# Fourteen adaLN weight products moved from TensorE to VectorE in a fused hybrid encoder layer

## The chip, the cores and the metric

The program runs on all 8 cores of one Trainium2 chip, one sequence of the batch on each; the cores do not talk to each other. The time is device microseconds (us) of the slowest core.

## The reference

Per core: x is (2048, 1024), c is (1024). One layer is a half-step SwiGLU FFN, a pair of attention mixers side by side, and a second half-step FFN. Each of the three sub-layers is wrapped the same way and takes its shift, scale and gate from c:

```python
mod = (silu(c) @ w_ada + b_ada).reshape(9, 1024)      # w_ada: (1024, 9216)
def sandwich(x, y_fn, g_pre, g_post, shift, scale, gate, weight):
    h = rms_norm(x, g_pre) * (1 + scale) + shift
    return x + weight * gate * rms_norm(y_fn(h), g_post)
x = sandwich(x, swiglu1, ..., mod[0], mod[1], mod[2], 0.5)   # FFN width 2816
x = sandwich(x, mixer,   ..., mod[3], mod[4], mod[5], 1.0)
x = sandwich(x, swiglu2, ..., mod[6], mod[7], mod[8], 0.5)
```

The mixer projects h to queries, keys and values, runs a sliding-window attention (group A) and a 9-chunk attention with a learned relative bias (group B), normalises each group and projects back. The bias of group B needs tables: `8 * bias + mask`, as the softmax scale is applied after it. The product with w_ada is a matrix times one vector: 9216 dot products of length 1024.

## The kernel before, in words

The sequence is done in two halves (`hf` 0 and 1) of 1024 rows: 8 tiles of 128 rows in `X` (fp32). Each half runs `gu_phase` (gate and up products of FFN 1), `down_phase` through `down_mix`, `mixer`, `gu_phase` and `down_phase` of FFN 2. All matmuls are bf16.

**Order.** A hand-written list fixes the order on each engine. `Sched.op` (from line 86) appends an instruction to its engine's in-order queue and works out from `reads` and `writes` which semaphores it waits for. Each instruction on VectorE also waits for an earlier one of VectorE whose result it reads or overwrites.

**gu_phase** (lines 609 to 654): step `i` does 8 matmuls for the gate (L635) and 8 for the up part (L638) of one 128x512 block, into PSUM banks that come round every three steps; ScalarE takes the silu (L643) into one of two `SG` buffers, VectorE multiplies (L645). `hooks` puts other work ahead of step `i`; in the first half `hooks_first` gives them (lines 1171 to 1186).

**down_phase** (lines 656 to 683): tile `t` is 44 matmuls (L666, L676) into banks 0 and 1 or 2 and 3, then `post_square` on ScalarE (L560), its root on GpSimd (L484, L486), `post_gate` and `post_add` on VectorE (L568, L592). In `down_mix` (lines 1188 to 1207) follow `front_square` (L495), its root on GpSimd, `front_scale` on VectorE (L502), and `back(1, t - 1, ..)`: 8 transposes on TensorE into banks 4 and 5, emptied by VectorE (L512, 4 instructions) and ScalarE (L509).

**Weights.** `ring_pump` (line 277) issues 1 MB weight loads (2 MB of fp32 in DRAM, made bf16 on the way) on GpSimd's queue, strictly in the order of the list made by `plan_half`; the next one goes out only when its slot is released. There are three slots in `RING` (`NSLOT` = 3), used round robin; at the start also five in `R2`, and slots 8 and 9 (`ADAB`) for six of the adaLN loads.

**adaLN.** w_ada is 18 items `(i, hh)`, i the row of `mod`, hh its half of 512 columns. `ada_mm` (lines 430 to 443) does an item on TensorE: 32 matmuls with a 128x128 weight block and a moving operand of one column (silu(c), `SC`), 4 columns in PSUM bank 7; VectorE adds the bias (L442). Items of rows 0 and 1 are done at the start. `ada_item` does the other fourteen: six (rows 2 to 4) as hooks of the first gu_phase at steps 15, 16, 19, 20, 24, 25, and eight (rows 5 to 8) in `down_mix(0)`, one ahead of each tile's post-norm. `make_gmod(s)` and `make_gg(s)` turn them into the factors of sub-layer s; `make_gg` computes a column on VectorE (L459), transposes it on TensorE (L462), copies it (L464) and stores it to DRAM, from where `load_gg` broadcasts it to 128 partitions (`GG`).

**Tables.** `table_op(ty)` (line 424) finishes a quarter of the bias table `EB` in one VectorE instruction (L425), ahead of tiles 3 to 6 of `down_mix(0)`.

**mixer** (line 685 on): `proj_T` of `("win", 4, 0)` (L711), four `proj_VA` (L740, emptied by VectorE, L745), release of that slot, `front_square` of tile 7, four `proj_V` (L725), with `front_scale` of tile 7 after the first, release of that slot; then the twelve `proj_T` of `("win", 0)`, `("win", 1)`, `("win", 2)`. In the first half, by the round robin, `("win", 4, 0)` takes the slot that item (7, 1) of w_ada frees, `("win", 3, 0)` that of (8, 0), `("win", 0)` that of (8, 1), and `("win", 1)` that of `("win", 4, 0)`. The attention follows.

## Time and profile before

| what | us |
|---|---|
| median of 3 runs | 1365.14 (1364.27 to 1462.91) |
| the profiled execution, its own time | 1369.62 |
| its span, first to last instruction, slowest core (7) | 1367.7 |
| spans of the other cores | 1358.3 to 1364.6 |
| TensorE busy | 1285.5 (94% of the span) |
| VectorE busy | 457.3 (33%) |
| ScalarE busy | 447.7 (33%) |
| GpSimd busy | 188.1 (14%) |

The granted clock of TensorE is a mean of 0.987 to 0.996 over the span on all cores. In the rows, a line says start, duration, engine, line of the kernel, operation, output <- input; the square bracket is the time that the engine sat idle before it and what ended that. A matmul of 512 columns is shown with about 0.38 us from issue to end, but they overlap: one starts every 0.216 us.

### The profile page before, as it was taken

Reading aid. Unit: us, or ns where it says so; the run is one execution under the profiler, and the core shown is the slowest. Engines: PE = TensorE matmul, PEld = TensorE weight load, DVE = VectorE, ACT = ScalarE, POOL = GpSimd, SP = SyncE. Lnnn points to the kernel's source line nnn. Section 1 sums busy time; section 2 is a strip of 40 time slices with the busy share of each in tenths; the row PEclk is TensorE's granted clock in tenths of the full one; section 3 lists DMA queues with packets and bytes.
Section 4 is the critical chain, followed back from the end, with each engine's and each line's share of the span. In section 5 each row is a group of like instructions: output and inputs, shape, how many; then the busy total and the mean of one; then the engine's idle time right before and its main releaser. Section 6 shows DMA issues by size and latency. Waiting matters only on the chain.

```text
span 1367.7 us, 21754 instructions; the slowest of 8 cores (1358.3 to 1367.7 us)
## 1 busy us (share of the span) xinstructions
PE 1285.5 (94%) x7941; PEld 611.2 (45%) x7941; DVE 457.3 (33%) x835; ACT 447.7 (33%) x902; POOL 188.1 (14%) x394
## 2 busy tenths in 40 slices
PE   2799999999989999999999999999998799999997
PEld 1344444554444444444444444444444344444443
DVE  2131122452454454222442122243143445522122
ACT  2241111342656552212341111233465655221110
POOL 3011101120121112101220000111011111200000
PEclk9999999999999999999999999999999999999999
DMA  9998977658243339993558756203542034899111
GB/s 174 173 201 144 169 130 125 113 88 158 47 85 73 69 69 163 169 156 122 170 144 156 126 101 113 38 0 65 91 84 41 2 63 92 146 162 159 43 47 61
DMA packets 32095, 148.24 MB, mean 108 GB/s; under 512 B 3274, under 2 KB 8567, under 8 KB 20344
## 3 DMA queue, kind: packets, MB, share of 16 engines
q0 software_dynamic: 26128, 129.64, 54.1%
q1 hardware_dynamic: 5864, 17.22, 3.5%
q8 instruction: 65, 1.06, 0.3%
q14 instruction: 38, 0.31, 0.1%
...
## 4 chain that ended last, share of the span: by engine, by line
PE 87%; DMA 4%; ACT 3%; DVE 2%; issue 2%; POOL 0%; DVEq 0%; ACTq 0%; POOLq 0%
PE psall L676 21%; PE psall L635 17%; PE psall L638 17%; PE psall L787 10%; PE psall L711 6%; PE psall L981 4%; DMA RING<-w_gu 3%; PE psall L878 3%; PE psall L725 2%; PE psall L916 2%; PE psall L888 1%; PE psall L666 1%; DMA R<-w_ada 1%; PE psall L524 1%; ACT R L894 1%
## 5 line engine op out<-in xcount | busy, mean ns | idle before, releaser
L676 PE MATMUL psall<-R 128*128 128x512 bf16 x1320 | 288.7, 379 | 0.0
L635 PE MATMUL psall<-HT,RING 128*128 128x512 bf16 x928 | 221.5, 382 | 6.0 <-DMA RING<-w_gu 4.9
L645 DVE TENSOR_TENSOR R<-SG,psall 128x512 bf16<-128x512 f32 x136 | 93.4, 687 | 381.3 <-ACT SG L643 357.7
L638 PE MATMUL psall<-HT,RING 128*128 128x512 bf16 x928 | 220.5, 381 | 0.0
L643 ACT ACTIVATE SG<-psall 128x512 f32<-128x512 f32 x136 | 81.2, 597 | 375.9 <-PE psall L638 375.7
L676 PEld LDWEIGHTS psall<-R 128*128 128x128 bf16 x1320 | 128.4, 98 | 151.2
L787 PE MATMUL psall<-HT,RING 128*128 128x512 bf16 x640 | 151.1, 387 | 4.2 <-ACT HT L509 2.4
L635 PEld LDWEIGHTS psall<-HT,RING 128*128 128x128 bf16 x928 | 90.7, 98 | 115.9 <-issue 10.8
L638 PEld LDWEIGHTS psall<-HT,RING 128*128 128x128 bf16 x928 | 91.2, 98 | 110.7 <-issue 3.1
L894 ACT ACTIVATE R<-psall 128x512 bf16<-128x512 f32 x202 | 109.7, 597 | 66.9 <-PE psall L888 50.9
L711 PE MATMUL psall<-HT,RING 128*128 128x512 bf16 x416 | 95.2, 380 | 0.2 <-ACT HT L509 0.2
L560 ACT ACTIVATE SG<-psall 128x1024 bf16<-128x1024 f32 x32 | 32.8, 1024 | 188.7 <-PE psall L676 188.7
L787 PEld LDWEIGHTS psall<-HT,RING 128*128 128x128 bf16 x640 | 60.0, 99 | 75.0 <-issue 18.9
L484 POOL TENSOR_SCALAR ST<-ST 128x1 f32<-128x1 f32 (+1 forms) x108 | 26.3, 244 | 419.8 <-ACT SG L560 184.2
L568 DVE TENSOR_TENSOR XH<-psall,GG 128x1024 f32<-128x1024 f32 x32 | 39.1, 1222 | 133.3 <-ACT SG L560 133.3
L509 ACT ACTIVATE HT<-psall,COLA,GMOD 128x128 bf16<-128x128 bf16 (+1 forms) x180 | 68.7, 464 | 23.3 <-DVE COLA L442 15.3
L285 POOL DMA_DIRECT2D RING<-w_gu x53 | 30.9, 586 | 317.7 <-PE psall L638 225.5
L486 POOL TENSOR_TENSOR ST<-ST,NHALF 128x1 f32<-128x1 f32 (+1 forms) x108 | 69.3, 641 | 16.7 <-POOL ST L484 1.3
L592 DVE SCALAR_TENSOR_TENSOR X<-XH,ST,X 128x1024 f32<-128x1024 f32 x48 | 61.6, 1284 | 10.5 <-DVE XH L568 5.1
L981 PE MATMUL psall<-R,HT 128*128 128x512 bf16 x256 | 61.0, 381 | 0.4 <-DVE HT L970 0.4
L711 PEld LDWEIGHTS psall<-HT,RING 128*128 128x128 bf16 x416 | 38.5, 98 | 45.6 <-issue 2.6
L495 ACT ACTIVATE SG<-X 128x1024 bf16<-128x1024 f32 x40 | 42.2, 1056 | 50.4 <-DVE X L592 48.6
...
## 6 DMA issues: line engine op xcount, KB each, us to landing
RING<-w_gu POOLq DMA_DIRECT2D x53, 1024.0 KB, 9.8
...
R<-w_ada POOLq DMA_DIRECT2D x10, 1024.0 KB, 20.5
RING<-w_in POOLq DMA_DIRECT2D x10, 1024.0 KB, 9.9
RING<-w_ada POOLq DMA_DIRECT2D x8, 1024.0 KB, 9.8
...
R<-w_gu POOLq DMA_DIRECT2D x5, 1024.0 KB, 54.0
...
```

The source lines that it names most:

```text
L486: S.op('pool', lambda e: e.tensor_tensor(out=ST[:, c3:c3 + n], in0=ST[:, c3:c3 + n], in1=NHALF[:, 0:n], op=ALU.pow), reads=k1 + [("nhalf", ...
L509: S.op('act', lambda e: e.activation(out=dst, in_=psrc, func=AF.Identity, bias=sh, scale=GMOD[:, s, k:k + 1]), reads=rd, writes=wkeys, cos ...
L592: S.op('dve', lambda e: e.scalar_tensor_tensor(out=X[:, t, :], in0=XH[:, xb, :], scalar=ST[:, c3:c3 + 1], in1=X[:, t, :], op0=ALU.mult, op ...
L635: e.matmul(PS[bG][:], lhsT=rb[:, k, jj * 128:(jj + 1) * 128], rhs=HT[:, k, tb * 512:(tb + 1) * 512], start=(k == 0), stop=(k == 7))
L638: ins = e.matmul(PS[bU][:], lhsT=rb[:, k, 256 + jj * 128:256 + (jj + 1) * 128], rhs=HT[:, k, tb * 512:(tb + 1) * 512], start=(k == 0), sto ...
L643: S.op('act', (lambda e, bG=bG, sgi=sgi: e.activation(out=SG[:, sgi, :], in_=PS[bG][:], func=AF.Silu)), reads=[ps_key(bG)], writes=[("sg", ...
L645: S.op('dve', (lambda e, bU=bU, sgi=sgi, j=j, tb=tb: e.tensor_tensor(out=AT[:, tb, j, :], in0=SG[:, sgi, :], in1=PS[bU][:], op=ALU.mult)), ...
L676: ins = e.matmul(PS[bk][:], lhsT=AT[:, t // 4, j, (t % 4) * 128:(t % 4 + 1) * 128], rhs=WD[:, j, hh * 512:(hh + 1) * 512], start=(j == 0), ...
L711: ins = e.matmul(PS[bank][:], lhsT=RING[:, slot, k, g * 128:(g + 1) * 128], rhs=HT[:, k, tb * 512:(tb + 1) * 512], start=(k == 0), stop=(k ...
L787: ins = e.matmul(PS[bank][:], lhsT=RING[:, slot, k, part * 256 + jj * 128:part * 256 + (jj + 1) * 128], rhs=HT[:, k, 0:512], start=(k == 0 ...
L894: S.op('act', (lambda e, r=r, pi=pi: e.activation(out=PT[pi], in_=PS[sb_[r]][:], func=AF.Exp, scale=0.125)), reads=[banks[r]], writes=[("p ...
L981: e.matmul(PS[6 + hh][:], lhsT=HT[:, k, m * 128:(m + 1) * 128], rhs=WOUT[:, hh, k, :], start=(k == 0), stop=False)
```

## The change

The fourteen items of rows 2 to 8 are no longer matmuls. The host stores their weights transposed (`w_adat`), so that a slot holds, for each of 128 output columns (partitions), four runs of 1024 weights. `ada_dot` multiplies one run by silu(c), broadcast to all partitions in bf16 (`SCB`, made at the start from a DRAM broadcast of c, `CB0`, by one ScalarE instruction), and sums it, in one `tensor_tensor_reduce` on VectorE; four of them make an item, and one more adds the bias. An item is done in two halves of two products each (`ada_dots`). In the first gu_phase the halves are hooks of steps 15 to 22 and 24 to 27. In `down_mix(0)` item t has its first half ahead of tile t's post-norm and its second between `front_square` and `front_scale` of tile t; the second half of the last item, (8, 1), comes in the mixer, after `front_scale` of tile 7. The slot is released after the fourth product. `make_gg` is split into `gg_col` and a later `gg_row`. The four `table_op` move from the down phase to the mixer, ahead of projections 1, 3, 5 and 7 of the twelve.

```diff
--- before.py
+++ after.py
@@ -170,7 +170,8 @@
 
     x_d = din("x", [SEQ, D]).ap()
     c_d = din("c", [8, 128]).ap()
-    wada_d = din("w_ada", [18, 128, 8, 512]).ap()
+    wada_d = din("w_ada", [4, 128, 8, 512]).ap()
+    wadat_d = din("w_adat", [14, 128, 4096]).ap()
     bada_d = din("b_ada", [72, 128]).ap()
     gpre_d = din("g_pre", [24, 128]).ap()
     gpost_d = din("g_post", [24, 128]).ap()
@@ -213,6 +214,7 @@
     COLA = sb("COLA", [128, 80], F32)
     COLB = sb("COLB", [128, 69], F32)
     MODT = COLA[:, 0:72]
+    ADOT = sb("ADOT", [128, 72], F32)
     GMOD = sb("GMOD", [128, 3, 8], F32)
     IDENT = sb("IDENT", [128, 128], F32)
     IDENTB = sb("IDENTB", [128, 128], BF16)
@@ -232,6 +234,8 @@
     PSB = PSALL[:].bitcast(BF16)
 
     GT = YB[0:8, 0:256].bitcast(F32)
+    SCB = KBP[:, 0:2, :].rearrange("p a b -> p (a b)")
+    CB0 = VBP[:].rearrange("p t e -> p (t e)").bitcast(F32)[:, 0:1024]
     JNK = SG[:].bitcast(BF16)[:, 0, :]
     VECA = R2[0:80, 2048:2176]
     VECB = R2[0:69, 2304:2432]
@@ -332,7 +336,8 @@
             ring_slot.append(slot)
 
         def ada(i, hh, slot=None):
-            add(("ada", i, hh), full(wada_d[2 * i + hh]), slot)
+            n = 2 * i + hh - 4
+            add(("ada", i, hh), lambda slot: (rbuf(slot).rearrange("p k c -> p (k c)"), wadat_d[n]), slot)
 
         for g in range(11):
             if hf == 0 and g in (8, 9):
@@ -388,6 +393,7 @@
         dma_sp(VECB[48:61, :], bqk_d, [("vecb", 2)], ch=("c", 5), regions=("R2",))
         dma_sp(VECB[61:69, :], ggrp_d, [("vecb", 3)], ch=("c", 6), regions=("R2",))
         dma_sp(BROW0, brow_d, [("brow", 0)], ch=("c", 7), regions=("R2",))
+        dma_sp(CB0, c_d.rearrange("a b -> (a b)").partition_broadcast(128), [("cb0",)], ch=("c", 9))
         dma_sp(SINK[:], sinks_d.partition_broadcast(128), [("sink",)], ch=("c", 8))
         S.op('pe', lambda e: e.transpose(out=PS[4][:, 0:80], in_=VECA, identity=IDENT[0:80, 0:80]),
              reads=[("veca", 0), ("veca", 1), ("ident",)], writes=[ps_key(4)], regions=("R2",))
@@ -400,6 +406,7 @@
         S.op('dve', lambda e: e.tensor_copy(out=IDENTB[:], in_=IDENT[:]), reads=[("ident",)], writes=[("identb",)])
         S.op('act', lambda e: e.activation(out=SC[:], in_=COLA[:, 72:80], func=AF.Silu),
              reads=[("cola",)], writes=[("sc",)])
+        S.op('act', lambda e: e.activation(out=SCB, in_=CB0, func=AF.Silu), reads=[("cb0",)], writes=[("scb",)])
         S.op('dve', lambda e: e.memset(EPSC[:], EPS), writes=[("epsc",)])
         S.op('dve', lambda e: e.memset(ONES[:], 0.0), writes=[("ones",)])
         S.op('pool', lambda e: e.memset(NHALF[:], -0.5), writes=[("nhalf",)])
@@ -443,10 +450,22 @@
                                               in1=COLA[:, c0:c0 + 4], op=ALU.add),
              reads=[ps_key(bank), ("cola",)], writes=[("modt", i, hh)])
 
-    def ada_item(i, hh):
+    def ada_dot(i, hh, cc):
         idx = plans[0][("ada", i, hh)]
-        ada_mm(rbuf(ring_slot[idx]), ring_keys(idx), i, hh)
-        ring_release(idx)
+        w = rbuf(ring_slot[idx]).rearrange("p k c -> p (k c)")[:, cc * 1024:(cc + 1) * 1024]
+        c0 = i * 8 + hh * 4 + cc
+        S.op('dve', lambda e: e.tensor_tensor_reduce(
+            out=w, in0=w, in1=SCB, scale=1.0, scalar=0.0, op0=ALU.mult, op1=ALU.add, accum_out=ADOT[:, c0:c0 + 1]),
+            reads=ring_keys(idx) + [("scb",)], writes=ring_keys(idx) + [("adot", c0)])
+        if cc == 3:
+            cs = slice(i * 8 + hh * 4, i * 8 + hh * 4 + 4)
+            S.op('dve', lambda e: e.tensor_tensor(out=MODT[:, cs], in0=ADOT[:, cs], in1=COLA[:, cs], op=ALU.add),
+                 reads=[("adot", c0 - q) for q in range(4)] + [("cola",)], writes=[("modt", i, hh)])
+            ring_release(idx)
+
+    def ada_dots(i, hh, half):
+        for cc in (2 * half, 2 * half + 1):
+            ada_dot(i, hh, cc)
 
     def make_gmod(s):
         S.op('dve', lambda e: e.scalar_tensor_tensor(out=GMOD[:, s, :], in0=MODT[:, (3 * s + 1) * 8:(3 * s + 1) * 8 + 8],
@@ -454,14 +473,16 @@
                                                      op0=ALU.add, op1=ALU.mult),
              reads=[("modt", 3 * s + 1, 0), ("modt", 3 * s + 1, 1), ("colb",)], writes=[("gmod", s)])
 
-    def make_gg(s, wgt):
+    def gg_col(s, wgt):
         gi = 3 * s + 2
         S.op('dve', lambda e: e.scalar_tensor_tensor(out=GC[:], in0=MODT[:, gi * 8:gi * 8 + 8], scalar=wgt,
                                                      in1=COLB[:, 24 + 8 * s:32 + 8 * s], op0=ALU.mult, op1=ALU.mult),
              reads=[("modt", gi, 0), ("modt", gi, 1), ("colb",)], writes=[("gc",)])
-        S.op('pe', lambda e: e.transpose(out=PS[7][0:8, 0:128], in_=GC[:], identity=IDENT[:]),
-             reads=[("gc",), ("ident",)], writes=[ps_key(7)])
-        S.op('dve', lambda e: e.tensor_copy(out=GT, in_=PS[7][0:8, 0:128]), reads=[ps_key(7)], writes=[("yb", 0)])
+
+    def gg_row(s, bank):
+        S.op('pe', lambda e: e.transpose(out=PS[bank][0:8, 0:128], in_=GC[:], identity=IDENT[:]),
+             reads=[("gc",), ("ident",)], writes=[ps_key(bank)])
+        S.op('dve', lambda e: e.tensor_copy(out=GT, in_=PS[bank][0:8, 0:128]), reads=[ps_key(bank)], writes=[("yb", 0)])
         dma_sp(ggd[s], GT, [("ggd", s)], reads=[("yb", 0)], ch=("ggd", s))
 
     def load_gg(s):
@@ -761,12 +782,19 @@
             proj_V(("win", 3, 0), t, (1, 6, 7, 0)[t])
             if t == 0:
                 front_scale(X[:, 7, :], [("X", 7)], 1, f7)
+                if hf == 0:
+                    ada_dots(8, 1, 1)
+                    gg_col(2, 0.5)
         ring_release(plan[("win", 3, 0)])
         n = 0
         for tag, dst3, b0, name in trio:
             for g in range(4):
                 if tag == ("win", 1) and g == 2:
                     back(1, 7, 1, 4)
+                if hf == 0 and tag == ("win", 1) and g == 0:
+                    gg_row(2, 5)
+                if hf == 0 and n in (1, 3, 5, 7):
+                    table_op(n // 2)
                 proj_T(tag, g, dst3, g, b0 + g, name, 0, (2, 3, 1, 0)[n % 4])
                 n += 1
         S.restart()
@@ -1164,7 +1192,8 @@
                 (KBP[:], KBT[:, :, 512:1024], [("KBT", j, 1) for j in range(4)]),
                 (VAP[:], VA[:, 4:8, :], [("VA", t) for t in range(4, 8)] + [("vaones",)]),
                 (VBP[:], VB[:, 4:8, :], [("VB", t) for t in range(4, 8)] + [("vbones",)]))):
-            dma_sp(dst, src, [("kvp", i)], reads=keys, ch=("kv", i), regions=("R2",))
+            dma_sp(dst, src, [("kvp", i)] + {1: [("scb",)], 3: [("cb0",)]}.get(i, []), reads=keys, ch=("kv", i),
+                   regions=("R2",))
 
     wd_late = {7: [8], 8: [9], 9: [10]}
 
@@ -1174,34 +1203,38 @@
                 front(X[:, t, :], [("X", t)], t % 4 % 3)
 
         def gates():
-            make_gg(0, 0.5)
+            gg_row(0, 7)
             load_gg(0)
         a = {9: [lambda: fronts((4, 5))], 10: [lambda: fronts((6,))],
              11: [lambda: wd_piece(0, 10), lambda: back(0, 4, 0, 6), lambda: fronts((7,))],
              12: [lambda: back(0, 5, 1, 6), lambda: back(0, 6, 2, 6)], 13: [lambda: back(0, 7, 0, 6)]}
-        for n, i in enumerate((15, 16, 19, 20, 24, 25)):
-            a.setdefault(i, []).append(lambda n=n: ada_item(2 + n // 2, n % 2))
-        a[17] = [gates]
-        a[26] = [lambda: make_gmod(1)]
+        for n, i in enumerate((15, 17, 19, 21, 24, 26)):
+            for half in range(2):
+                a.setdefault(i + half, []).append(lambda n=n, half=half: ada_dots(2 + n // 2, n % 2, half))
+        a[18].append(lambda: gg_col(0, 0.5))
+        a[20].append(gates)
+        a[27].append(lambda: make_gmod(1))
         return a
 
     def down_mix(hf):
         def before(t):
             if hf != 0:
                 return
-            ada_item(5 + t // 2, t % 2)
-            if t == 1:
-                make_gg(1, 1.0)
-            if t == 5:
+            ada_dots(5 + t // 2, t % 2, 0)
+            if t == 3:
+                gg_row(1, 7)
+            if t == 6:
                 make_gmod(2)
-            if t == 7:
-                make_gg(2, 0.5)
-            if 3 <= t < 7:
-                table_op(t - 3)
 
         def after(t):
             if t < TPH - 1:
-                front(X[:, t, :], [("X", t)], t % 2)
+                c3 = front_square(X[:, t, :], [("X", t)])
+            if hf == 0 and t < 7:
+                ada_dots(5 + t // 2, t % 2, 1)
+                if t == 1:
+                    gg_col(1, 1.0)
+            if t < TPH - 1:
+                front_scale(X[:, t, :], [("X", t)], t % 2, c3)
             if t >= 1:
                 back(1, t - 1, (t - 1) % 2, 4)
         down_phase(hf, False, before, after)
@@ -1284,6 +1317,7 @@
         def _(e):
             run_engine(e, 'sp')
     es.close()
+    mybir.codegen_inst_isa_subclasses(nc)
     return nc
 
 _NC_CACHE = {}
@@ -1317,8 +1351,10 @@
     def down(a):
         return np.ascontiguousarray(f(inp[a])[0].reshape(11, 2, 128, 1024).transpose(0, 2, 1, 3))
 
+    w_ada = f(inp["w_ada"])[0]
+    w_adat = np.ascontiguousarray(w_ada[:, 2048:].reshape(D, 14, 4, 128).transpose(1, 3, 2, 0)).reshape(14, 128, 4096)
     shared = {
-        "w_ada": cols(f(inp["w_ada"])[0], 512), "b_ada": f(inp["b_ada"])[0].reshape(72, 128),
+        "w_ada": cols(w_ada[:, 0:2048], 512), "w_adat": w_adat, "b_ada": f(inp["b_ada"])[0].reshape(72, 128),
         "g_pre": np.ascontiguousarray(g_pre), "g_post": np.ascontiguousarray(g_post),
         "w_gu1": gu("w_gate1", "w_up1"), "w_gu2": gu("w_gate2", "w_up2"),
         "w_down1": down("w_down1"), "w_down2": down("w_down2"),
```

## Rows read from the trace of the kernel before

**Rows 1.** The page, part 4: chain that ended last, by engine

```profile
PE 87%; DMA 4%; ACT 3%; DVE 2%; issue 2%; POOL 0%; DVEq 0%; ACTq 0%; POOLq 0%
```

**Rows 2.** Timeline of TensorE in the first down projection: start us, us, engine line op

```profile
225.57 0.94 PE L437 MATMUL psall<-SC,RING 128*128 128x1 bf16 x32
...
226.38 9.66 PE L676 MATMUL psall<-R 128*128 128x512 bf16 x44
...
237.50 0.27 PE L462 MATMUL psall<-IDENT,GC 128*8 128x128 f32 x1 [0.69 <-DVE GC L459]
```

**Rows 3.** Timeline of the first FFN's gate and up products

```profile
117.13 0.69 DVE L645 TENSOR_TENSOR R<-SG,psall 128x512 bf16<-128x512 f32 x1 [3.49 <-ACT SG L643]
...
118.04 0.27 PE L462 MATMUL psall<-IDENT,GC 128*8 128x128 f32 x1 [1.78 <-DVE GC L459]
...
149.66 0.94 PE L437 MATMUL psall<-SC,R 128*128 128x1 bf16 x32 [1.06 <-DMA R<-w_ada]
```

**Rows 4.** Chain of waits in order of time, down projection of the second half: start us, us

```profile
887.46 9.50 PE psall L676 x44
...
897.40 9.50 PE psall L676 x44
```

**Rows 5.** Timeline of one tile of the first down projection, VectorE and GpSimd

```profile
291.65 1.22 DVE L425 SCALAR_TENSOR_TENSOR EB<-EB,MASK 128x1024 bf16<-128x1024 bf16 x1
...
292.78 1.22 DVE L568 TENSOR_TENSOR XH<-psall,GG 128x1024 f32<-128x1024 f32 x1
...
294.18 1.29 DVE L592 SCALAR_TENSOR_TENSOR X<-XH,ST,X 128x1024 f32<-128x1024 f32 x1 [0.18 <-DVE XH L568]
...
296.87 0.22 POOL L484 TENSOR_SCALAR ST<-ST 128x1 f32<-128x1 f32 x1 [3.21 <-ACT SG L495]
...
297.92 0.75 DVE L502 TENSOR_SCALAR XH<-X,ST 128x1024 bf16<-128x1024 f32 x1 [2.44 <-POOL ST L486]
...
298.58 1.09 DVE L512 TENSOR_SCALAR HT<-psall,GMOD,COLA 128x128 bf16<-128x128 bf16 x4
```

**Rows 6.** Timeline of VectorE and GpSimd side by side

```profile
86.02 0.77 DVE L502 TENSOR_SCALAR XH<-X,ST 128x1024 bf16<-128x1024 f32 x1 [0.90 <-POOL ST L486]
...
86.06 0.77 POOL L484 TENSOR_SCALAR ST<-ST 128x1 f32<-128x1 f32 x1
```

**Rows 7.** DMA issues at 109, 126, 292 and 302 us; last column: issue to landing

```profile
R<-w_ada POOLq DMA_DIRECT2D x1, 1024.0 KB, 10.5
...
R<-w_ada POOLq DMA_DIRECT2D x1, 1024.0 KB, 17.5
...
RING<-w_in POOLq DMA_DIRECT2D x1, 1024.0 KB, 9.3
...
RING<-w_in POOLq DMA_DIRECT2D x1, 1024.0 KB, 12.3
```

**Rows 8.** Timeline around the start of the mixer, first half, then second half

```profile
301.27 0.94 PE L437 MATMUL psall<-SC,RING 128*128 128x1 bf16 x32
...
307.51 1.89 PE L725 MATMUL psall<-RING,HT 128*128 128x512 bf16 x8
...
315.27 1.03 PE L711 MATMUL psall<-HT,RING 128*128 128x512 bf16 x4
...
936.56 0.61 PE L524 MATMUL psall<-IDENTB,XH 128*128 128x128 bf16 x8
...
943.33 0.75 DVE L502 TENSOR_SCALAR XH<-X,ST 128x1024 bf16<-128x1024 f32 x1 [0.74 <-POOL ST L486]
```

**Rows 9.** Chain of waits in order of time, start of the kernel

```profile
6.00 39.24 DMA RING<-w_gu
...
45.59 3.57 PE psall L635 x8
```

**Rows 10.** Busy time of each stretch; third number from the end is the granted clock

```profile
95.00:98.00 3.00, 3.00 (x13) 1.35 (x12) 1.10 (x4) 1.50 (x4) 0.00 (x0) 0.50 1.01 153
```

**Rows 11.** The page, part 3: the queue of SyncE's transfers

```profile
q1 hardware_dynamic: 5864, 17.22, 3.5%
```

## The prediction

> **What bounds the kernel now.** I read the page first. TensorE is busy 94% of the span, and part 4 puts 87% of the chain that ended last on it [rows 1]. So a microsecond on TensorE's queue, or a wait there, is worth a microsecond almost anywhere; the other engines count only where TensorE comes to wait for them. Next I read TensorE's timeline where the moved work stands. Of an item's 32 one-column matmuls the row shows 0.94 us, but the next work starts 0.81 us after them (225.57 to 226.38), and that is the price in the queue [rows 2]. Beside it stand waits that belong to the moved work: 0.69 us for the column of `make_gg` [rows 2], 1.78 us for the same in the first FFN and 1.06 us for a late w_ada load [rows 3]. Where no adaLN work stands, in the second half, a tile of the down phase takes 9.94 us, 9.50 of it matmuls [rows 4].
>
> **TensorE, what goes.** First FFN: six items at 0.81 are 4.9; the waits of 1.78 and 1.06 go too, as `gg_row` comes two steps after `gg_col`, and no matmul waits for a w_ada load any more: 7.7. The transposes of `gg_row` stay. Down phase, tiles 0 to 6: seven items 5.7, and one wait of 0.69: 6.4. Sum -14.1. The eighth item and the last `make_gg` lie behind the last tile and are counted with the mixer.
>
> **VectorE in the down phase.** 56 products of 128x1024 bf16 appear, four per tile. No such instruction is in the trace. Nearest is `table_op`, two bf16 inputs of the same size: 1.22 us, with the next instruction 1.13 us after its start; one that waits for its forerunner on VectorE starts 0.18 us after its end, so 1.40 apart [rows 5]. The four products write the same slot keys, so each waits for the one before. Bounds: 0.4 (the instruction with one input and 1024 elements takes 0.75, and half of that) to 2.5 (twice `table_op`); I take 1.22. VectorE's round per tile is then gate 1.40, add 1.20, products 1.40 + 1.40 + 1.40 + 1.13, bias add about 0.1, scale 0.67, four evacuations 1.02 [rows 5]: 9.7 us of TensorE's 9.94 [rows 4]. It fits with 0.2 to spare. Before, VectorE idled there, for 2.44 us ahead of the scale alone [rows 5]. What gives way if it doesn't fit: the evacuations of `back` end about 1 us before TensorE needs bank 4 again, so the first microsecond of lag costs nothing and every further one is TensorE's.
>
> Something that makes it not fit is in the trace: GpSimd's add of 0.22 us [rows 5] took 0.77 when it started with VectorE's L502, and both ended together [rows 6]. GpSimd's two root instructions (L484, L486) now fall among the second pair of products, and `front_scale` waits for them. If they wait for one product, the scale comes some 0.7 us later, the round is 10.4, and 7 tiles lose 0.45 each, less the free 1 us: 2.2. I take 1.5; bounds 0 and 5 (products of 1.4 and that wait).
>
> [...]
>
> **First FFN: the ring.** A step is 16 matmuls at 0.216 (9.50 / 44), 3.45 us. VectorE has its multiply of 0.69 [rows 3] and now two products, 2.5: 3.2 of 3.45, so it keeps up but can't catch up. Before, an item's slot came free at its matmuls, at steps 15, 16, 19, 20; now after its second half, in steps 16, 18, 20, 22. The loads that take these slots are wanted at steps 19, 21, 24, 26, which leaves 7 to 11 us, and such a load lands after 10.5 us when the queue is empty and 17.5 when it isn't [rows 7]. So VectorE waits for loads, with its multiplies behind it in the queue. TensorE is covered by its three pairs of banks, about two steps (6.9 us); behind that it waits too. Lags of 3 to 8 us against that cover: I take 1.3, bounds 0 and 5. GpSimd's queue behind these loads (gate/up weights 8 to 10, the first pieces of w_down) goes out up to 10 us later; these are wanted at step 32 and later, and in the next phase.
>
> **Start of the mixer.** This is the dear part. The slot of item (8, 1) is also that of `("win", 0)`, and is now released only after the fourth product, behind `front_scale` of tile 7. With T the end of the last tile's matmuls, the second half's mixer shows when that scale ends: T = 936.56, scale 943.33 + 0.75, so T + 7.5 [rows 8]. Two products bring T + 10.1. Then comes the load: 9.3 us in an empty queue, 12.3 beside the GG broadcast [rows 7]; the broadcast goes out shortly before, so 11: T + 21.1, bounds 19.4 and 22.5. Before, the first matmul on that slot started at T + 14.0 (301.27 to 315.27), the eighth item included [rows 8]. It would be ready at T + 14.3 now: `("win", 3, 0)` is held back in the same way (slot free 7.1 us after tile 6, landed 9.3 later, so T + 6.5) and the four V products take 7.8 (307.51 to 315.27) [rows 8]. Cost against before: +7.1, bounds 5.4 and 8.5; TensorE stands idle for nearly 7 us. `("win", 1)` leaves right behind `("win", 0)` and is needed 7 us after it, so it is in time. The table operations fall between projections where VectorE has over 2 us free per projection; if not, a bank is a microsecond late and four are in use: 0.
>
> **The clock behind that wait.** At the start, after a wait of nearly 5 us, eight matmuls took 3.57 us [rows 9], where eight at 0.216 take 1.73. [...] So a wait of 7 us may cost once more 1.8; bounds 0 and 3.
>
> **The prologue.** It is bound by transfers: the chain waits 39.24 us for w_gu [rows 9]. `CB0` adds 0.52 MB ahead of them. SyncE's queue moved 17.22 MB in 3.5% of the span [rows 11], 0.36 MB per us: 1.5 us; bounds 0.5 and 3.4 (the 153 GB/s of the stretch at 95 us [rows 10]). ScalarE waits for `CB0` in front of the first squares, maybe 5 us, but TensorE waits there for w_ada and w_gu anyway; without this cover the 5 us would be lost.
>
> **The sum.** -14.1 + 1.5 (VectorE) + 1.3 (ring) + 7.1 (mixer) + 1.8 (clock) + 1.5 (prologue) = -0.9 us, on the profiled execution's 1369.62 (its span of 1367.7 and 1.9 around it): 1368.7. The median of the runs, 1365.14, is 4.5 lower, so 1364.2. With all terms at their best, -14.1 + 5.4 + 0.5 = -8.2, 1357; at their worst, -14.1 + 5 + 5 + 8.5 + 3 + 3.4 = +10.8, 1376. A change of over 2% (27 us) is about what a measurement of this kernel can tell from none.
>
> **Rivals.**
> - *VectorE becomes the bound of the down phase* (slower than before). Place: the seven tiles; price: 4 x (d - 1.28) us per tile, d a product's length, 1.28 being where the round fills 9.94. It decides from d = 1.40: there 28 x (d - 1.28) less the free 1 us is 2.4, the 1.5 of the sum and the 0.9 of gain. At d = 1.5 it is 6.2, less the free 1 us, in place of the 1.5: +3.7, and the mixer's release another 1.6 later: 1369.5. At d = 2.3 a tile takes 14, 29 us in all, and the first FFN adds some 18: 1410. For it: no row shows the instruction, and ScalarE's summing form has a second instruction behind it. [...]
> - *The products are short*, near 0.7 us. VectorE then never lags and catches up in the first FFN, the release comes 1 us earlier and the load in a calm queue: -14.1 + 5.4 + 1.8 + 1.5 = -5.4, 1359.7; with the clock kept 1358. For it: both inputs are bf16. Against: so were `table_op`'s, and it took 1.22. [...]
> - *The ring in the first FFN is the dear part*: the last load lands 18 us after its issue, with the multiplies of two steps behind it. TensorE then waits 6 or 7 us there, in place of 1.3: 1369.5. For it: 17.5 in rows 7. Against: part of those 17.5 was queueing behind loads that now go out at other times.
>
> **How the numbers follow.** Forecast 0.5; VectorE the bound 0.2 (0.04 of it with products of over 2 us); short products 0.2; the ring 0.1. The range takes the forecast's bounds and the near cases, 1355 to 1375; about a tenth and a half lies outside it. The near cases of both signs lie within 2%; slower by more needs the slow product: 0.05. Faster by more would need 27 us, and only 14 are there: 0.01. Same: 0.94. The forecast's own range is 1360 to 1369.
>
> **What would show it.** Right: no L437 between 100 and 302 us; tiles 0 to 6 of the first down phase about 10.0 to 10.3 us apart; products of 1.2 us; one wait of TensorE of 5 to 8 us for RING<-w_in at the first projection on `("win", 0)`, at a lower clock after it; short waits for VectorE's multiply near steps 27 to 29; first w_gu matmul 1 to 3 us later than 45.59. Wrong: tiles over 10.7 us apart (VectorE the bound); no wait for w_in, which would make the change worth over 8 us; or a wait of over 3 us in the first FFN.

## The result and the profile after

| what | before | after |
|---|---|---|
| median of the runs made side by side, us (10 of each) | 1364.28 | 1370.33 |
| ratio after / before, 95% interval | | 1.004 (1.003 to 1.0051) |
| the profiled execution, its own time | 1369.62 | 1370.27 |
| spans of its cores | 1358.3 to 1367.7 | 1358.4 to 1368.6 |
| slowest core, median over the runs (before: those of the experiments) | 1362.9 | 1368.5 |
| mean of the eight cores, median over the runs (the same) | 1359.7 | 1363.4 |
| TensorE busy | 1285.5 | 1263.3 |
| VectorE busy | 457.3 | 523.8 |

The change costs 6 us, 0.4%, where 1364.2 was forecast, 0.9 below the 1365.14 of before. That is inside the stated range, but the forecast was a small gain and the measurement is a loss: the interval excludes no change. The profiled execution of before was a long one: a second one took 1363.95 (first experiment), and its first FFN 1.5 us less. Some executions of most kernels ran in a slower state; the medians of the times count them, which moves none by more than 0.3 us, and the ratios, means and slowest cores leave them out.

First the page of after, part 1, and the line of part 4 that answers to [rows 1]:

```profile
PE 1263.3 (92%) x7352; PEld 598.4 (44%) x7493; DVE 523.8 (38%) x947; ACT 448.6 (33%) x903; POOL 203.7 (15%) x394
...
PE 79%; DMA 6%; DVE 5%; issue 4%; ACT 3%; POOL 1%; DVEq 0%; ACTq 0%; POOLq 0%
```

TensorE has lost 22 us of work and the span has not shrunk. What it lost on the chain (87% to 79%) VectorE, DMA and issue have taken. The 14 items were 14 x 0.81 = 11.3 us of its queue; the busy sum counts each at 0.94, and some records of other matmuls are missing (L697 shows 1292 for its 1320 weight loads), so it overstates the gain; the two pages are also of different cores (7 before, 2 after).

The spans of the cores, with the mean granted clock:

```profile
core 0: 1358.9 us, clock 0.995
core 1: 1367.7 us, clock 0.987
core 2: 1368.6 us, clock 0.988
core 3: 1358.8 us, clock 0.994
core 4: 1362.7 us, clock 0.993
core 5: 1358.4 us, clock 0.994
core 6: 1366.7 us, clock 0.990
core 7: 1360.3 us, clock 0.989
```

All cores run one program on data of one size, and still three of them are 8 to 10 us behind three others in this execution. The metric takes the last.

I cut each core's timeline at the first TensorE instruction of each stage and took the mean over the eight cores. "Before" is the second profile of before, which is a usual run; the last column is core 2 of after.

| stage, us | before | after | difference | after, core 2 |
|---|---|---|---|---|
| start to the first w_gu matmul | 45.2 | 49.1 | +3.9 | 49.6 |
| first FFN, gate and up | 167.6 | 162.3 | -5.3 | 164.5 |
| down phase to the first mixer projection | 87.4 | 80.7 | -6.7 | 80.7 |
| from there to the first V product | 4.0 | 6.7 | +2.8 | 6.7 |
| V products, to the first matmul on `("win", 0)` | 7.8 | 13.8 | +6.0 | 15.3 |
| rest of the first half's mixer | 225.9 | 227.9 | +2.0 | 227.9 |
| everything after it | 821.6 | 822.3 | +0.7 | 824 |

So the gain came (12.0 us in the two stages that held the items), and 15.4 went out again, 8.8 of it at the start of the mixer (item (8, 1) and the last `make_gg`, 1.5 us, stood ahead of that cut before and are among the 6.7). Of the +6 us, 3.7 are in the mean of the cores and 1.9 in the distance of the slowest from that mean (3.2 before, 5.1 after). The last row, +0.7, is no more than this stage varies: it takes 821.6 to 822.9 over all the kernels that were profiled.

The products, by form, part of the groups by line of after, core 2 (busy us, mean ns of one | idle before, releaser):

```profile
L457 DVE CUSTOM_DVE_ANT_0 RING<-RING,KBP 128x1024 bf16<-128x1024 bf16 x32 | 39.1, 1221 | 2.3
L457 DVE CUSTOM_DVE_ANT_0 R<-R,KBP 128x1024 bf16<-128x1024 bf16 x24 | 29.4, 1223 | 13.4 <-DMA R<-w_adat 11.7
```

The price is that of `table_op` [rows 5]. The idle time of the second line is new: VectorE waits 11.7 us for loads of w_adat in the first FFN, where before TensorE waited 1.06 for w_ada [rows 3].

A tile of the down phase, timeline of VectorE and GpSimd, core 2 of after, answering to [rows 5]:

```profile
226.56 1.28 DVE L613 SCALAR_TENSOR_TENSOR X<-XH,ST,X 128x1024 f32<-128x1024 f32 x1 [0.19 <-DVE XH L589]
227.77 1.22 DVE L457 CUSTOM_DVE_ANT_0 RING<-RING,KBP 128x1024 bf16<-128x1024 bf16 x1
228.91 0.08 DVE L457 DVE_READ_ACCUMULATOR2_ANT ADOT<- 128x1 f32 x1
229.14 1.23 DVE L457 CUSTOM_DVE_ANT_0 RING<-RING,KBP 128x1024 bf16<-128x1024 bf16 x1
229.25 1.19 POOL L505 TENSOR_SCALAR ST<-ST 128x1 f32<-128x1 f32 x1 [3.17 <-ACT SG L516]
...
230.59 0.57 POOL L507 TENSOR_TENSOR ST<-ST,NHALF 128x1 f32<-128x1 f32 x1
...
231.26 0.75 DVE L523 TENSOR_SCALAR XH<-X,ST 128x1024 bf16<-128x1024 f32 x1 [0.62 <-POOL ST L507]
```

Products start 1.37 apart: 1.22 and a second instruction of 0.08 that reads the sum. GpSimd's first root instruction, 0.22 us before [rows 5], is issued just behind the start of a product and takes 1.19; both end at 230.4. VectorE's scale then waits 0.62 for the root. VectorE's round is 10.29 us (for example from one `post_add` at 267.11 to the next at 277.39), and TensorE shows it only from tile 3 on:

```profile
243.04 0.61 PE L545 MATMUL psall<-IDENTB,XH 128*128 128x128 bf16 x8
...
253.09 0.61 PE L545 MATMUL psall<-IDENTB,XH 128*128 128x128 bf16 x8
...
263.42 0.61 PE L545 MATMUL psall<-IDENTB,XH 128*128 128x128 bf16 x8 [0.23 <-DVE HT L533]
```

The last line is 10.33 after the one above it, that one 10.05 after the first; a tile without adaLN work takes 9.94 [rows 4].

The start of the mixer, from the timelines of TensorE, VectorE and GpSimd, answering to [rows 8] (core 2; the last matmul of tile 7 ends at T = 294.11):

```profile
301.55 2.63 PE L746 MATMUL psall<-RING,HT 128*128 128x512 bf16 x7 [2.84 <-DVE R L766]
...
303.83 1.23 DVE L457 CUSTOM_DVE_ANT_0 RING<-RING,KBP 128x1024 bf16<-128x1024 bf16 x1
...
305.61 1.16 POOL L289 DMA_DIRECT2D RING<-w_in  x2 [3.92 <-DVE GC L478]
```

```profile
305.61 11.05 DMA RING<-w_in
...
316.80 6.03 PE psall L732 x14
```

The second fence is the chain of waits. The last product ends at T + 11, the load of `("win", 0)` goes out at T + 11.5, lands 11.05 later, and TensorE, done with V at T + 16.8, stands 5.85 us. The last half microsecond before the load goes out is the bias add and `gg_col`, behind which its row puts it (DVE GC). All eight cores have this wait, of 3.3 to 5.85 us, 4.9 in the mean. Its next 14 matmuls take 6.03, 0.43 each, twice the 0.216 of a calm stretch. The engines' windows give the granted clock (third figure from the end; then DMA share and GB/s), 0.53 of full first, 1.00 after:

```profile
317.00:323.00 6.00, 5.95 (x15) 2.17 (x15) 1.88 (x2) 0.00 (x0) 0.00 (x0) 0.53 1.02 172
323.00:340.00 17.00, 16.95 (x85) 7.95 (x85) 8.26 (x13) 4.83 (x9) 0.00 (x0) 1.00 0.95 163
```

### The profile page after: what moved, and what is told of

Same layout as the page of the kernel before. It is cut to its first block, busy times and chain, and to the rows that moved or that the text cites. A ratio compares the mean times of both kernels' runs of the same rounds, so it can differ in the third digit from the quotient of the medians.

```text
span 1368.6 us, 20855 instructions; the slowest of 8 cores (1358.4 to 1368.6 us)
## 1 busy us (share of the span) xinstructions
PE 1263.3 (92%) x7352; PEld 598.4 (44%) x7493; DVE 523.8 (38%) x947; ACT 448.6 (33%) x903; POOL 203.7 (15%) x394
## 3 DMA queue, kind: packets, MB, share of 16 engines
q1 hardware_dynamic: 6008, 17.74, 3.7%
## 4 chain that ended last, share of the span: by engine, by line
PE 79%; DMA 6%; DVE 5%; issue 4%; ACT 3%; POOL 1%; DVEq 0%; ACTq 0%; POOLq 0%
PE psall L697 18%; PE psall L656 16%; PE psall L659 15%; PE psall L815 9%; PE psall L732 6%; PE psall L1009 4%; DMA RING<-w_gu 3%; PE psall L906 2%; DMA R<-w_adat 2%; PE psall L944 2%; PE psall L916 1%; PE psall L687 1%; PE psall L746 1%; PE psall L545 1%; ACT R L922 1%
## 5 line engine op out<-in xcount | busy, mean ns | idle before, releaser
L697 PE MATMUL psall<-R 128*128 128x512 bf16 x1292 | 286.0, 379 | 1.5
L656 PE MATMUL psall<-HT,RING 128*128 128x512 bf16 x907 | 218.6, 381 | 8.9 <-DMA RING<-w_gu 6.8
L659 PE MATMUL psall<-HT,RING 128*128 128x512 bf16 x912 | 217.9, 379 | 0.9
L697 PEld LDWEIGHTS psall<-R 128*128 128x128 bf16 x1320 | 128.4, 98 | 151.5
L815 PE MATMUL psall<-HT,RING 128*128 128x512 bf16 x620 | 144.5, 379 | 5.6 <-ACT HT L530 2.6
L656 PEld LDWEIGHTS psall<-HT,RING 128*128 128x128 bf16 x928 | 90.8, 98 | 117.7 <-issue 10.1
L505 POOL TENSOR_SCALAR ST<-ST 128x1 f32<-128x1 f32 (+1 forms) x108 | 35.7, 330 | 458.7 <-ACT SG L581 209.7
L732 PE MATMUL psall<-HT,RING 128*128 128x512 bf16 x404 | 96.7, 388 | 7.1 <-DMA RING<-w_in 5.8
L581 ACT ACTIVATE SG<-psall 128x1024 bf16<-128x1024 f32 x32 | 32.8, 1024 | 183.1 <-PE psall L697 183.1
```

The source lines that it names most:

```text
L656: e.matmul(PS[bG][:], lhsT=rb[:, k, jj * 128:(jj + 1) * 128], rhs=HT[:, k, tb * 512:(tb + 1) * 512], start=(k == 0), stop=(k == 7))
L659: ins = e.matmul(PS[bU][:], lhsT=rb[:, k, 256 + jj * 128:256 + (jj + 1) * 128], rhs=HT[:, k, tb * 512:(tb + 1) * 512], start=(k == 0), sto ...
L697: ins = e.matmul(PS[bk][:], lhsT=AT[:, t // 4, j, (t % 4) * 128:(t % 4 + 1) * 128], rhs=WD[:, j, hh * 512:(hh + 1) * 512], start=(j == 0), ...
L732: ins = e.matmul(PS[bank][:], lhsT=RING[:, slot, k, g * 128:(g + 1) * 128], rhs=HT[:, k, tb * 512:(tb + 1) * 512], start=(k == 0), stop=(k ...
L815: ins = e.matmul(PS[bank][:], lhsT=RING[:, slot, k, part * 256 + jj * 128:part * 256 + (jj + 1) * 128], rhs=HT[:, k, 0:512], start=(k == 0 ...
```

## The experiments

Ratios are to the kernel before on the same chip, with their 95% interval. "Mean" is that of the eight cores, "slowest" the slowest core, each a median over the runs (before 1359.7 and 1362.9; after 1363.4 and 1368.5). Differences to after are between medians of different series and good to about 1 us. "Lost to the clock" is a sum over stretches of 3 to 5 us, in each TensorE's busy time times the share of full speed that was not granted, as a mean over the cores.

**1. The kernel before, again.** No edit.

> The kernel before once more, for a second profile to set the changed kernel's beside. The changed kernel's profile differs from that of before mostly at four places, as means over the eight cores: first w_gu matmul 3.6 us later, first FFN 6.8 us shorter, down phase 6.8 us shorter, start of the mixer up to the first projection on win 0 8.8 us longer. Together that is nearly zero, yet the measured difference of the medians is 6 us. If the first profile of before was a long one (its 1369.62 against a median of 1364.28), this one should be about 1364, and the missing microseconds should show at one or more of these places. If not, it is 1368 or more again.

1363.95 us; the cores 1356.9 to 1362.4. The first profile of before is 5.7 us longer, 1.5 of it in the first FFN and the rest spread over later stages and cores. The 1.5 is the clock: in the first FFN the first profile loses 2.4 us to it and the second 0.8. Absolute terms taken from it are a little high; the waits in the first FFN, from which a term of the prediction was made, are the same in both.

**2. The last two items on TensorE.** What holds back `("win", 3, 0)` and `("win", 0)` goes; twelve items stay on VectorE.

```diff
+ON_PE = [(8, 0), (8, 1)]
...
     def ada_dots(i, hh, half):
+        if (i, hh) in ON_PE:
+            if half == 0:
+                ada_item(i, hh)
+            return
```

> The changed kernel with the last two items, (8, 0) and (8, 1), as matmuls on TensorE again; all the rest stays on VectorE. Theory: the dear part is the late release of the slot that win 0 takes. From the first projection of the mixer to the first on win 0 it should take about 12 us again in place of 20.5, with no wait for a w_in load, against 2 x 0.81 + 0.7 us more in the down phase: 5 to 7 us less than the changed kernel, 1364 or below. Rival: the wait only moves, to win 1 or into the attention (whose order is fixed and partly waits for ScalarE), or the loss sits in VectorE's busy down phase: then 2 us less at most, 1368 or more.

1359.6 us, ratio 0.9969 (0.9957 to 0.998): 10.7 below after for two items of fourteen. V comes 4.57 us after the first projection and `("win", 0)` 7.84 after V, as before. TensorE pays 0.9 us more in the down phase (81.6). The start of the mixer is the dear part, and the change without it is a gain. Two things went here together, the late release and eight products of VectorE; experiments 8 and 10 take them apart. The tables, which this kernel has in the mixer, cost nothing there that can be seen: the rest of the mixer takes 226.2 us here, and 225.9 and 225.5 in experiments 7 and 11, against 225.9 before.

**3. The broadcast of c later.** Its DMA waits for the first gate step, and the silu is a hook of step 14.

```diff
-        dma_sp(CB0, c_d.rearrange("a b -> (a b)").partition_broadcast(128), [("cb0",)], ch=("c", 9))
...
+    def c_load():
+        dma_sp(CB0, c_d.rearrange("a b -> (a b)").partition_broadcast(128), [("cb0",)], reads=[("AT", 0, 0)], ch=("c", 9))
...
+        a = {2: [c_load], 14: [c_silu], 9: [lambda: fronts((4, 5))],
```

> The changed kernel with the broadcast of c and its silu moved from the start into the first FFN (load ahead of step 2, silu ahead of step 14). Theory: the broadcast stands in front of the weight loads that bound the start, and costs 3 to 4 us there, more than the 1.5 that its bytes are worth: first w_gu matmul back near 45.5 us in place of 49, 3 us less in all, 1367. Rival: the first matmul is as late, because its loads vary from run to run, or the same bytes cost as much a little later: 1370, no change.

1369.66, ratio 1.0039 (1.0025 to 1.0054): no different from after. The start is back at 45.3, but the first FFN is 4.2 us longer (166.6). Timeline of TensorE, core 2:

```profile
85.62 1.89 PE L654 MATMUL psall<-HT,R 128*128 128x512 bf16 x8 [3.35 <-DVE XH L521]
```

A wait of 3.35 us near 85 us, where core 2 of after waits 0.72. The profile puts it down to VectorE on this core and two others, and to the load itself on five (2.9 to 4.4 us), as on core 4, where after has no wait:

```profile
85.49 1.89 PE L654 MATMUL psall<-HT,R 128*128 128x512 bf16 x8 [3.56 <-DMA R<-w_gu]
```

The DMA engines have no slack there: on core 2 of before, of after and of this run their share is 0.98 to 1.08 in every stretch of 5 to 14 us from 6 to 100 us. So the bytes cost as much at this later place as at the start.

**4. The broadcast alone, in the kernel before.** Only the DMA into `CB0` and the silu into `SCB` are added; nothing reads them.

> The kernel before, with only the broadcast of c and its silu added at the start; its result is not used. Theory (the prologue term is the broadcast): first w_gu matmul 3 to 4 us later than in before, and 3 to 4 us more in all, 1367.5 to 1368. Rival (it is something else of the change): within 1 us of before.

1366.83, ratio 1.002 (1.001 to 1.003): 2.0 us by the medians and 2.7 by the ratio. The first w_gu matmul starts at 48.2 instead of 45.2. Chain of waits, core 3:

```profile
6.00 42.91 DMA RING<-w_gu
49.26 3.29 PE psall L639 x8
```

The wait for w_gu is 42.91 us, where it was 39.24 [rows 9] (and 38.29 and 39.49 on this core in the two profiles of before). It is the load that is late and not ScalarE's silu, since TensorE is released by RING.

**5. The same broadcast made on the chip.** c is read as one row of 4 KB, two matmuls with a matrix of ones spread its silu over the partitions, ScalarE copies it.

```diff
-        dma_sp(CB0, c_d.rearrange("a b -> (a b)").partition_broadcast(128), [("cb0",)], ch=("c", 9))
+        dma_sp(CB0[0:1, :], c_d.rearrange("(o a) b -> o (a b)", o=1), [("cb0",)], ch=("c", 9))
...
+            S.op('pe', lambda e, b=b: e.matmul(PS[6 + b][:], lhsT=ONES[:, :], rhs=SCB[:, b * 512:(b + 1) * 512],
+                                               start=True, stop=True),
```

> The changed kernel with silu(c) taken from one row of 4 KB and spread to 128 partitions by two matmuls with a block of ones and one ScalarE copy, ahead of step 4 of the first FFN, in place of the broadcast of 0.52 MB. Theory: in the run with the late broadcast the bytes cost the same again near step 10, since the queues are full until about 100 us; without the bytes both places are free. First w_gu matmul near 45.4 us, no new wait near 86 us, 3 us less than the changed kernel: 1367. Rival: the earlier start only meets the other weight loads earlier, and the first FFN grows by what the start gained: 1370.

1367.5, ratio 1.0024 (1.0014 to 1.0034): 2.8 us better than after. The start is at 45.5, a gain of 3.6; the first FFN is 164.1 instead of 162.3, so half of the start's gain is lost there. A longer wait behind the loads of w_adat is only a small part of it: TensorE waits 2.3 us for VectorE's multiplies against 2.2 in after, mean of the cores. All its waits of that stage together are 0.6 longer, the two new matmuls take 0.43, and 0.5 more is lost to the clock; 0.3 stays open.

**6. The first two items on TensorE.** Slots that the ring wants first are free as early as before.

> The changed kernel with items (2, 0) and (2, 1), the first two of the first FFN, as matmuls on TensorE again, so that their two slots come free at steps 15 and 17. Theory: the waits of VectorE for later w_adat loads (up to 7.3 us) and of TensorE behind them (0.8 to 3.6 us by core) come from the late release; they shrink to under 1 us, most on the cores that had them longest, so that the slowest core gains 2 us net of 2 x 0.81: 1368. Rival: these loads are late because the queue is full, whatever the release: then 1.6 us more, 1372.

1366.13, ratio 1.0012 (1.0002 to 1.0021). Between 100 and 212 us TensorE has no wait at all, on any of the eight cores; in after it waits 1.1 to 3.5 us there, 2.15 in the mean. The mean of the cores is 1361.1, 2.3 below after, but the slowest is 1364.2, 4.3 below: the distance between the two falls from 5.1 to 3.1. The same two places in after, timeline of TensorE, core 2 and then core 0:

```profile
153.49 1.89 PE L656 MATMUL psall<-HT,R 128*128 128x512 bf16 x7 [1.88 <-DVE R L666]
...
162.00 1.89 PE L656 MATMUL psall<-HT,R 128*128 128x512 bf16 x8 [1.41 <-DVE R L666]
```

```profile
150.22 1.89 PE L656 MATMUL psall<-HT,R 128*128 128x512 bf16 x8 [0.82 <-DVE R L666]
...
157.80 1.89 PE L656 MATMUL psall<-HT,R 128*128 128x512 bf16 x8 [0.48 <-DVE R L666]
```

VectorE's multiply is late by a load, and how late differs by core: 3.3 us in all on core 2, 1.3 on core 0. Behind it on core 2 stood this wait of VectorE:

```profile
150.14 1.23 DVE L457 CUSTOM_DVE_ANT_0 R<-R,KBP 128x1024 bf16<-128x1024 bf16 x1 [7.32 <-DMA R<-w_adat]
```

**7. Experiments 2 and 5 together.**

> Items (8, 0) and (8, 1) on TensorE together with the spreading of c by two matmuls. Theory (the two losses are independent and add up): 1359.6 less 2 to 3, 1357, which is 0.5% under before. Rival: the start's gain is given back in the first FFN, where VectorE then waits longer for the w_adat loads: 1359.5.

1358.53, ratio 0.9952 (0.9937 to 0.9967). 1.1 us below experiment 2, where experiment 5 alone gave 2.8; the first FFN (165.1, against 163.6 in experiment 2) takes back 1.5 of the 2.5 that the start gave.

**8. Short products.** Each product goes over 512 of its 1024 weights; the other half of every one of the fourteen items' sums is left out.

```diff
-        w = rbuf(ring_slot[idx]).rearrange("p k c -> p (k c)")[:, cc * 1024:(cc + 1) * 1024]
+        w = rbuf(ring_slot[idx]).rearrange("p k c -> p (k c)")[:, cc * 1024:cc * 1024 + 512]
```

> The changed kernel with products over 512 of the 1024 weights, so each of the fourteen items is only half summed; all waits, loads and releases stay. It tells VectorE's time from the order of the slots. Theory: VectorE's load makes the down phase 1.3 us and the way to the first V projection 2.7 us longer, and the release of win 0's slot later by that lag of 2.6 and two half products, 1.1: down phase 79.5 us, first V projection back at 4.0 after the first projection, the wait for the w_in load about 2 to 3 us in place of 6; about 6 us less in all, 1364. Rival (the order of the slots alone makes the wait): the wait stays over 5 us, 1368.

1364.1, ratio 0.9996 (0.9985 to 1.0007). Products take 0.69 us, the down phase is 79.2, no more than eight tiles at their own 9.94 [rows 4], so VectorE no longer lags, and V comes 0.9 us sooner. The wait for `("win", 0)` stays. Core 4, timeline of GpSimd and TensorE:

```profile
300.72 1.16 POOL L289 DMA_DIRECT2D RING<-w_in  x2 [2.85 <-DVE GC L478]
...
311.59 8.60 PE L732 MATMUL psall<-HT,RING 128*128 128x512 bf16 x28 [6.78 <-DMA RING<-w_in]
```

The load goes out at T + 9.4 (T is 291.3 on this core) where it was T + 11.5, but V ends earlier by more, and TensorE waits 6.78 us (2.5 to 6.9 over the cores). The length of the product is not what makes this wait; the place of the release behind tile 7's root and scale is left, and experiment 10 moves it. What the length makes is the lag: 1.5 us in the down phase, 1.5 from the first projection to `("win", 0)` (19.1 against 20.5), and less waiting of TensorE for late multiplies in the first FFN (0.8 against 2.15). The slowest core is 4.0 above the mean in place of 5.1. The time is 6.2 below after.

**9. Four items on TensorE, ten on VectorE, c by TensorE** (experiments 2, 5 and 6 together).

```diff
+ON_PE = [(2, 0), (2, 1), (8, 0), (8, 1)]
```

> Items (2, 0), (2, 1), (8, 0) and (8, 1) on TensorE, ten on VectorE, c spread by two matmuls. Theory: the three repairs are independent. The waits of the first FFN go as they did with the first two items alone, which took 4 us off the slowest core and 2 off the mean of the cores; on top of 1358.5 that is 1355, and the slowest core should lie no more than 3.5 us above the mean of the eight. Rival: with the start repaired the w_adat loads are late whatever the release: 1358 to 1360.

**1355.69**, ratio 0.9938 (0.9925 to 0.995): 8.6 us below before, 14.6 below after, and the best of all. Cores:

```profile
core 0: 1353.1 us, clock 0.992
core 1: 1350.3 us, clock 0.994
core 2: 1349.1 us, clock 0.996
```

The mean is 1351.3 and the slowest 1354.0, 2.7 apart. TensorE waits nowhere between 100 and 214 us, on any core.

**10. Order alone.** All fourteen items stay on VectorE; only the second half of (8, 1) comes before tile 7's post-norm instead of behind its scale.

```diff
             ada_dots(5 + t // 2, t % 2, 0)
+            if t == 7:
+                ada_dots(8, 1, 1)
+                gg_col(2, 0.5)
...
-                if hf == 0:
-                    ada_dots(8, 1, 1)
-                    gg_col(2, 0.5)
```

> The changed kernel with the second half of item (8, 1) ahead of the post-norm of tile 7, in place of behind its front_scale. All fourteen items stay on VectorE, and its work is the same; only the order differs. Theory: the place of the release makes the wait. The slot comes free 5 to 6 us earlier, while the V projections start up to 2.6 us later, since VectorE's casts stand behind the two products: the first projection on win 0 comes 17 to 18 us after the first projection of the mixer in place of 20.5, with at most 1 us of wait for the load: 3 us less than the changed kernel, plus some clock kept, 1366. Rival (VectorE's load is what counts, and the order only moves it): 1370.

1364.69, ratio 1.0001 (0.9992 to 1.0011): 5.6 us below after, by moving two statements. Core 5, timeline of TensorE:

```profile
303.76 3.57 PE L746 MATMUL psall<-RING,HT 128*128 128x512 bf16 x8 [5.62 <-DVE R L766]
```

Now V waits, for VectorE's casts behind the products, and the load is under way meanwhile. From the first projection to `("win", 0)` it is 19.3 us against 20.5, a gain of only 1.2; the rest of that mixer is 224.7 against 227.9. V's own matmuls run slow behind their wait, as the row shows (eight in 3.57 us, as at the start of the kernel [rows 9]). The stage behind gives 3.1 more, and that is the clock: TensorE loses 1.1 us to it there, where after loses 4.4. The first FFN was 1.5 longer in this execution, 1.0 of it lost to the clock.

**11. Only the first FFN's six items on VectorE**, c by TensorE.

> Only the six items of the first FFN on VectorE, the eight of the down phase on TensorE as in before, c spread by two matmuls, tables in the mixer. It gives the worth of the first FFN's half of the move. From the profiles the first FFN is 3.5 to 5 us shorter than in before when it is entered as early as in before; the one wait for the late GC column at tile 7 and the eight items stay: 1360 to 1361. Rival (the gain lies in the down phase, and the first FFN's is eaten by its own waits and their spread over the cores): 1363.5 or more.

1361.42, ratio 0.9978 (0.9968 to 0.9988). Against experiment 7 (1358.53) the six items of the down phase that experiment 7 has on VectorE too are worth 2.9 us in the time; the stage itself shows 4.6 (86.2 against 81.6), 0.77 for each, so nearly nothing of an item's 0.81 is lost to VectorE there.

The stages of all of them, us, mean of the eight cores of the profiled execution:

| kernel | start | first FFN | down | to V | V to win 0 | mixer |
|---|---|---|---|---|---|---|
| before, again | 45.2 | 167.6 | 87.4 | 4.0 | 7.8 | 225.9 |
| after | 49.1 | 162.3 | 80.7 | 6.7 | 13.8 | 227.9 |
| 2, last two on TensorE | 48.1 | 163.6 | 81.6 | 4.6 | 7.8 | 226.2 |
| 3, c later | 45.3 | 166.6 | 80.7 | 7.0 | 13.4 | 226.9 |
| 4, c alone | 48.2 | 167.4 | 87.4 | 4.0 | 8.0 | 225.6 |
| 5, c by TensorE | 45.5 | 164.1 | 80.7 | 7.0 | 13.3 | 227.3 |
| 6, first two on TensorE | 48.6 | 161.3 | 80.7 | 7.7 | 12.7 | 227.0 |
| 7, 2 and 5 | 45.7 | 165.1 | 81.6 | 4.9 | 7.9 | 225.9 |
| 8, short products | 48.6 | 161.7 | 79.2 | 5.9 | 13.2 | 228.1 |
| 9, 2, 5 and 6 | 46.1 | 162.7 | 81.6 | 4.6 | 7.8 | 226.6 |
| 10, order alone | 48.5 | 163.9 | 80.7 | 9.6 | 9.7 | 224.7 |
| 11, first FFN alone | 45.3 | 164.5 | 86.2 | 4.6 | 7.8 | 225.5 |

The start moves in two groups, 45.2 to 46.1 without the broadcast and 48.1 to 49.1 with it. V to `("win", 0)` moves in two: 7.8 to 8.0 where (8, 1) is on TensorE, 12.7 and more where its release is behind the scale. The first FFN moves by 1 to 2 us without an edit to it (162.3, 163.6 and 163.9 in after and experiments 2 and 10), and most of that is the clock: 0.8, 1.8 and 1.8 us are lost to it there.

## Why the prediction was wrong, and what it had right

The sum came to 0.9 us less than before, and 6 us more was measured. The step that failed most is the prologue, whose bytes were priced at the mean rate of a queue over the whole span: 1.5 us for what measured 3.9. The second is one that the sum does not have: it takes all cores as equal, and the slowest moved 1.9 us further from the mean. The third is the first FFN, where the waits came out larger and the gain smaller than written, 1.1 us together. The first alone turns the sign, -0.9 + 2.4 = +1.5. The mechanism of the mixer, the largest cost, was right. That 1370 lies inside the range of 1355 to 1375 is owed to its width; it is outside the forecast's own 1360 to 1369.

Measured against the second profile of before, means of the cores, in the prediction's own stretches (T is the end of tile 7's matmuls; it lies 0.7 us ahead of the first projection in after and 2.2 in before):

| term | forecast | measured | shown by |
|---|---|---|---|
| prologue | +1.5 | +3.9 | stages; experiment 4 alone gives +3.0 |
| first FFN, TensorE's part and the ring | -7.7 + 1.3 = -6.4 | -5.3 | stages |
| down phase to T | -6.4 + 1.5 = -4.9 | -5.2 | 80.7 - 0.7 against 87.4 - 2.2 |
| T to `("win", 0)` | +7.1 | +7.2; core 2 +8.7 | 6.7 + 13.8 + 0.7 = 21.2 against 14.0 |
| clock behind it | +1.8 | +2.0 (1.3 to 2.4) | mixer stage, 227.9 against 225.9, 226.6 in experiment 9 and 225.5 in 11; lost to the clock 4.4 against 1.8 |
| everything later | 0 | +0.7 | stages |
| sum | -0.9 | +3.3 | |
| slowest core above the mean | 0 | +1.9 | runs |

The sum of the profiles is 0.4 below the 3.7 of the runs, and the slowest core's span leaves 0.4 of the 6 us of the time; these two are not explained.

**Right:** TensorE's gain in the down phase, VectorE's lag and, above all, the mixer. The prediction called it the dear part and priced it at 7.1 in a wait of TensorE for RING<-w_in; the mean is 7.2; the wait is 5.85 on core 2 and 4.9 in the mean, where nearly 7 was written. Experiment 2 takes it out, with eight products, and the time falls by 10.7; experiment 10 moves the release alone and gets 5.6. Small parts of it were off and cancel: V was late at T + 7.4, not T + 6.5, on core 2 since VectorE's four casts (L766) stood behind the lagging products (so on four cores; on the other four the wait of 2.7 to 3.7 us is for w_in, as the prediction had it), and the load went out at T + 11.5 for T + 10.1, because the scale of tile 7 ended at T + 8.4 for T + 7.5 and the bias add and `gg_col` come before the issue. The load on a fast core landed sooner than 11: on core 0 8.5 us after its issue, against 11.1 on core 2. Product length (1.22), GpSimd behind the second pair of products, tiles 10.0 to 10.4 apart and late multiplies in the first FFN were as written.

GpSimd's root took as long as a product, as the prediction supposed from [rows 6]: its 0.22 us became 1.19, and it ended with the product. The 2.2 us that the prediction's arithmetic makes of such a wait was too dear, as the round came to 10.29 us and not 10.4; with the long root there, the down phase lost 1.2 (80.7 against eight times 9.94), or 1.5 against the short products.

For the product `table_op` was the right row: 1.22 us there [rows 5], and the summing form took 1221 ns for the same 1024 elements and 0.08 us for reading the sum. ScalarE's summing form has such a second instruction too, of 0.19 us (L495 `ACTIVATION_READ_ACCUMULATOR` in the trace of before, 40 of them, mean 191 ns).

**Wrong, first: the prologue.** "SyncE's queue moved 17.22 MB in 3.5% of the span [rows 11], 0.36 MB per us: 1.5 us". The share is one of 16 engines' packet time in a whole span, most of it calm; at the start the engines are full of weights (a share of 1.01 to 1.04 on core 2 of before, 168 to 216 GB/s, from 6 to 45 us), and 0.52 MB displace as much of them: an estimate from these rates is 2.4 to 3.1 us. Experiment 4 shows 3.0 us in the stage and 2.0 to 2.7 in the time; the six kernels with the broadcast at the start lie 2.9 to 3.9 above before. The upper bound of the prediction, 3.4 at 153 GB/s, was the right row: it was the rate of a stretch in which the queues are full [rows 10]. Experiment 3 shows that the one other place tried is no cheaper, and experiment 5 that 4 KB are.

**Wrong, second: the first FFN.** 1.3 was taken for lags of 3 to 8 us against a cover of 6.9. The gain that came is 5.3, not 6.4, and the profiles show where the 1.1 is: TensorE's waits for late multiplies are 2.15 us in the mean, not 1.3 (1.1 to 3.5 by core; 3.3 on core 2), and the wait for w_ada that was to go, 1.06 in the one row read [rows 3], is 0.6 in the mean over the cores. The clock has no part in it: 0.8 us is lost to it in after and in the second profile of before.

**Wrong, third, and not in the sum at all: the slowest core.** Every term was a time of one core. Where an engine waited for loads, the term had a spread over the cores: the first FFN took 160.3 to 164.5 us, and V to `("win", 0)` 12.8 to 15.3, with cores 1, 2 and 6 long in both. The slowest then stands 5.1 us above the mean, 3.2 before. Experiments 6 and 9, which take the waits of the first FFN away, bring it back to 3.1 and 2.7; but so do experiments 2 and 10, which keep those and take away the wait for `("win", 0)` (3.1 and 3.2). That the distance comes from the waits on loads fits this, but which of the two makes it is not shown; experiment 7, without the second, still has 4.0 in five executions. Nor are the same three cores late each time: over the eight executions of after core 1 lies 3.8 us above the mean of the cores, core 2 1.9 below. And a part is the clock alone: of the 9.7 us between cores 2 and 0 in the profile, 2.7 lie behind the first half's mixer, which the edit does not touch and where core 2 lost 4.3 us to the clock and core 0 nothing; core 7 lost 5.3 and 7.1 there in the two profiles of before. Why a load is slow on one core and not on another no run shows.

**The rivals.** VectorE as the bound by the length of a product did not happen: that length was 1.22, well under the 1.40 from which it was to decide. Still, from tile 3 on the tile takes VectorE's round of 10.29, because of GpSimd's root, so VectorE is the bound there, by 0.35 us a tile. Short products: no, and experiment 8 tested what they would be worth: 6.2 us below after, where the rival's 1359.7 stood 4.5 below the forecast. The reason given there, an earlier release, is a part of it: the load goes out 2 us sooner and the stretch up to `("win", 0)` is 1.5 shorter, but the wait for w_in stayed. The ring dear in the first FFN: in part, 2.15 us of waits in the mean and 3.3 on the slowest core for the 6 to 7 of that rival. Of the signs that the prediction named, one held on the core that it was read from and not in the mean: the first w_gu matmul came at 47.7 us on core 7, 1 to 3 us later than 45.59 as written, but at 49.1 over the cores.
